# A two-layer hybrid encoder trunk: mixing products in three places, q tiles rotated ahead of their norm's factors, the first output tile's banks taken ahead of the merged tiles

## The diff under test

There are three changes. The five mixing units are no longer made in one place: units 0 and 1 come ahead of the last two turned prep tiles, unit 2 after them, and units 3 and 4 after the scores of the first head pair, on TensorE, VectorE and in the plan. A q tile's rotary part is rotated as soon as its values are there, and the norm's factors are multiplied in afterwards. The first output tile's two banks are taken after the first merged unit; two places in the ring are skipped later, while these banks are held.

```diff
@@ -212,6 +212,7 @@
 PREPS = len(S_TILES) + len(P_TILES)
 SPREADS = CACHE_TILES + PT_
 
+MIXES = [(0, 1), (2,), (3, 4)]
 S_SPANS = [(0, 512), (512, 512), (1024, 64)]
 S_TRANS = [(0, 4), (4, 4), (8, 1)]
 HEAD_PAIRS = HEADS // 2
@@ -301,14 +302,23 @@
             ring.close(u)
         for j, last in enumerate((L["v_half"], L["v"][-1], L["u_half"], L["u"][-1])):
             slots.used(w[2 + j], last)
-        prep(L["s_preps"], S_TILES, range(1, len(S_TILES) + 2))
-        L["mix"] = [ring.add("mix_out") for _ in range(5)]
+        L["mix"] = []
+
+        def mix(tiles):
+            L["mix"] += [ring.add("mix_out") for _ in tiles]
+
+        prep(L["s_preps"], S_TILES, range(1, len(S_TILES)))
+        mix(MIXES[0])
+        prep(L["s_preps"], S_TILES, range(len(S_TILES), len(S_TILES) + 2))
+        mix(MIXES[1])
         L["s_steps"] = steps = [{} for _ in range(HEAD_PAIRS)]
         for n in range(HEAD_PAIRS + 2):
             if n >= HEAD_PAIRS:
                 prep(L["p_preps"], P_TILES, [n - HEAD_PAIRS])
             if n < HEAD_PAIRS:
                 steps[n]["s"] = [ring.add("s_exp") for _ in S_SPANS]
+            if n == 0:
+                mix(MIXES[2])
             if 1 <= n <= HEAD_PAIRS:
                 steps[n - 1]["t"] = [ring.add("pt_dve"), ring.add("pt_act"), ring.add("pt_dve")]
             if n >= 2:
@@ -326,11 +336,25 @@
                 steps[n - 3]["o"] = ring.add("o_out")
         slots.used(L["wq"], L["p_preps"][-3]["up"][1])
         slots.used(L["wkv"], L["p_preps"][-1]["up"][1])
-        L["mt"] = {k: ring.add("merged_out") for k in MERGED}
+        L["mt"] = {KT: ring.add("merged_out")}
+        if len(ring.units) % 2:
+            ring.skip()
+        first = ring.open("wo_added")
+        first_tile = [first, ring.place(first.freed)]
+        for k in MERGED[1:7]:
+            L["mt"][k] = ring.add("merged_out")
+        for _ in first_tile:
+            ring.skip()
+        for k in MERGED[7:]:
+            L["mt"][k] = ring.add("merged_out")
+        for u in first_tile:
+            ring.close(u)
         L["w_o"] = [slots.load(dmas=2) for _ in range(4)]
         if len(ring.units) % 2:
             ring.skip()
-        L["wo"] = {m: [ring.add("wo_added", with_last=h > 0) for h in range(2)] for m in W_O_ORDER}
+        L["wo"] = {W_O_ORDER[0]: first_tile}
+        for m in W_O_ORDER[1:]:
+            L["wo"][m] = [ring.add("wo_added", with_last=h > 0) for h in range(2)]
         for j, n in enumerate(L["w_o"]):
             slots.used(n, L["wo"][W_O_ORDER[2 * j + 1]][1])
 
@@ -1491,18 +1515,21 @@
                                             rs[rows, nope].unsqueeze(2).to_broadcast([rows.stop, HEADS, NOPE]), ALU.mult)
                     if t["what"] == "q":
                         xr = x[:, :, NOPE:QK]
-                        link(dve.tensor_tensor(xr, xr, rs[:, rope].unsqueeze(2).to_broadcast([P, HEADS, ROPE]), ALU.mult))
-
-                        turned = raw[:, L["wq"] % 2, 2 * HEADS * QK:2 * HEADS * QK + HEADS * ROPE]
-                        parts = (turned.rearrange("p (h c) -> p h c", h=HEADS), rot[:, :, :])
-                        for e in range(2):
-                            ins = dve.tensor_tensor(parts[e], xr,
-                                                    trig_q[:, tile, e, :].unsqueeze(1).to_broadcast([P, HEADS, ROPE]), ALU.mult)
-                        link(ins)
-                        h = ROPE // 2
-                        dve.tensor_tensor(xr[:, :, 0:h], parts[0][:, :, 0:h], parts[0][:, :, h:ROPE], ALU.subtract)
-                        ins = dve.tensor_tensor(xr[:, :, h:ROPE], parts[1][:, :, 0:h], parts[1][:, :, h:ROPE], ALU.add)
+                        ins = dve.tensor_tensor(xr, xr, rs[:, rope].unsqueeze(2).to_broadcast([P, HEADS, ROPE]), ALU.mult)
                     ins.then_inc(tile_normed, 1)
+
+                def q_rotated(t):
+
+                    xr = tm[:, t["seq"] % 4, :, NOPE:QK]
+                    turned = raw[:, L["wq"] % 2, 2 * HEADS * QK:2 * HEADS * QK + HEADS * ROPE]
+                    parts = (turned.rearrange("p (h c) -> p h c", h=HEADS), rot[:, :, :])
+                    for e in range(2):
+                        ins = dve.tensor_tensor(parts[e], xr,
+                                                trig_q[:, t["tile"], e, :].unsqueeze(1).to_broadcast([P, HEADS, ROPE]), ALU.mult)
+                    link(ins)
+                    h = ROPE // 2
+                    dve.tensor_tensor(xr[:, :, 0:h], parts[0][:, :, 0:h], parts[0][:, :, h:ROPE], ALU.subtract)
+                    link(dve.tensor_tensor(xr[:, :, h:ROPE], parts[1][:, :, 0:h], parts[1][:, :, h:ROPE], ALU.add))
 
                 def preps_run(todo, steps, between=lambda n: None):
                     for n in steps:
@@ -1513,6 +1540,8 @@
                             prep_asked(todo[n])
                         if 1 <= n <= len(todo) and not early:
                             prep_normed(todo[n - 1])
+                        if n < len(todo) and todo[n]["what"] == "q":
+                            q_rotated(todo[n])
                         between(n)
 
                 def v_affine(n):
@@ -1530,26 +1559,29 @@
                 preps_run(L["s_preps"], range(1, len(S_TILES) + 2), v_affine)
 
 
-                for g2 in range(4):
+                def mix_taken(g2):
+
                     u = L["mix"][g2]
                     filled(dve, u)
-                    for e in range(2):
-                        g = 2 * g2 + e
-                        dst = ug[:, 0:PT_, g * GDIM:(g + 1) * GDIM]
-                        ins = dve.scalar_tensor_tensor(
-                            out=dst, in0=ps[:, u.bank, e * 256:(e + 1) * 256].rearrange("p (t d) -> p t d", t=PT_),
-                            scalar=gT[:, G_BS + GROUPS * l + g:G_BS + GROUPS * l + g + 1], in1=dst, op0=ALU.add, op1=ALU.mult)
+                    if g2 < 4:
+                        for e in range(2):
+                            g = 2 * g2 + e
+                            dst = ug[:, 0:PT_, g * GDIM:(g + 1) * GDIM]
+                            ins = dve.scalar_tensor_tensor(
+                                out=dst, in0=ps[:, u.bank, e * 256:(e + 1) * 256].rearrange("p (t d) -> p t d", t=PT_),
+                                scalar=gT[:, G_BS + GROUPS * l + g:G_BS + GROUPS * l + g + 1], in1=dst,
+                                op0=ALU.add, op1=ALU.mult)
+                    else:
+                        for g in range(GROUPS):
+                            dst = ug[DEC:P, PT_, g * GDIM:(g + 1) * GDIM]
+                            ins = dve.scalar_tensor_tensor(
+                                out=dst, in0=ps[DEC:P, u.bank, g * GDIM:(g + 1) * GDIM],
+                                scalar=gT[DEC:P, G_BS_S + GROUPS * l + g:G_BS_S + GROUPS * l + g + 1], in1=dst,
+                                op0=ALU.add, op1=ALU.mult)
                     ins.then_inc(S["mix_out"], 1)
-                u = L["mix"][4]
-                filled(dve, u)
-                for g in range(GROUPS):
-                    dst = ug[DEC:P, PT_, g * GDIM:(g + 1) * GDIM]
-                    ins = dve.scalar_tensor_tensor(
-                        out=dst, in0=ps[DEC:P, u.bank, g * GDIM:(g + 1) * GDIM],
-                        scalar=gT[DEC:P, G_BS_S + GROUPS * l + g:G_BS_S + GROUPS * l + g + 1], in1=dst,
-                        op0=ALU.add, op1=ALU.mult)
-                ins.then_inc(S["mix_out"], 1)
-
+
+                for g2 in MIXES[0] + MIXES[1]:
+                    mix_taken(g2)
 
                 dve.wait_ge(v_stored, 16 * (l + 1))
                 for n in range(HEAD_PAIRS + 2):
@@ -1562,6 +1594,9 @@
                             ins = dve.tensor_reduce(mx[:, 4 * (n % 2) + e:4 * (n % 2) + e + 1], bank(u, cols=w), AX.X, ALU.min)
                         link(ins)
                         dve.tensor_reduce(nm[:, n % 4, 0:1], mx[:, 4 * (n % 2):4 * (n % 2) + 3], AX.X, ALU.min).then_inc(nm_ready, 1)
+                    if n == 0:
+                        for g2 in MIXES[2]:
+                            mix_taken(g2)
                     if 1 <= n <= HEAD_PAIRS:
                         m = n - 1
                         for j in (0, 2):
@@ -2074,27 +2109,30 @@
                 pe.wait_ge(raw_loaded[L["wkv"] % 2], slots.landed[L["wkv"]])
                 emptied(pe, L["ct"][2])
                 emptied(pe, L["ct"][3])
-                preps_run(L["s_preps"], range(1, len(S_TILES) + 2))
-
-
+                def mix(g2):
+
+                    u = L["mix"][g2]
+                    free(u)
+                    if g2 < 4:
+                        for e in range(2):
+                            g = 2 * g2 + e
+                            ins = pe.matmul(ps[:, u.bank, e * 256:(e + 1) * 256].rearrange("p (t d) -> p t d", t=PT_),
+                                            wsT[:, g, :], gv[:, 0:PT_, g * GDIM:(g + 1) * GDIM], start=True, stop=True)
+                    else:
+                        for g in range(GROUPS):
```

(25 more changed lines are left out.)

## The program it belongs to

```python
def hybrid_layer(x, pos, ckv_past, kr_past, p):
    z = rms_norm(x, p['g_mix']) @ p['w_in']
    q_lat, c_kv, k_r, u, v = jnp.split(z, SPLITS, axis=-1)
    q = (rms_norm(q_lat, p['g_q_lora']) @ p['w_q_up']).reshape(B, S, N_HEADS, QK_HEAD)
    q_nope = rms_norm(q[..., :QK_NOPE], p['g_qn'])
    q_rope = apply_rope(rms_norm(q[..., QK_NOPE:], p['g_qr']), cos[:, None, :], sin[:, None, :])
    ...
    o_att = block_causal_attention(q, k, v_att, pos, kpos)      # 8 heads
    # gMLP: u * (W_s v + b), one masked 128x128 W_s for each of 8 groups
    o_gm, v_rows = spatial_gating(u, v, p['gm_ln_g'], p['gm_ln_b'], p['gm_w_s'], p['gm_b_s'])
    merged = jnp.concatenate([rms_norm(o_att, p['g_out_att']).reshape(B, S, ATTN_WIDTH),
                              rms_norm(o_gm, p['g_out_gm']).reshape(B, S, GMLP_WIDTH)], axis=-1)
    x = x + merged @ p['w_o']
    h2 = rms_norm(x, p['g_ffn'])
    return x + (jax.nn.silu(h2 @ p['w_gate']) * (h2 @ p['w_up'])) @ p['w_down'], c_kv, k_r, v_rows
```

## Where the time went without the edit

| | before |
|---|---|
| median of 3 runs | 1406.43 us (1401.91 to 1406.65) |
| profiled execution: time, span | 1408.31 us, 1406.5 us |
| TensorE busy | 1349.6 us (96%) |
| VectorE, GpSimd, ScalarE busy | 912.5, 855.4, 600.2 us |
| granted TensorE clock, mean | 0.983 of full speed |

### Profiler output for the unedited kernel

One profiled execution on the slowest core, in us unless ns is written; L12 is line 12 of the kernel. 1 busy time (PEld: TensorE's weight loads), 2 busy tenths in 40 slices (PEclk: granted clock), 3 DMA queues, 4 the chain that ended last, 5 costly groups with the idle time before them and its releaser, 6 DMA issues.

```text
span 1406.5 us, 25387 instructions
## 1 busy us (share of the span) xinstructions
PE 1349.6 (96%) x9462; PEld 1245.9 (89%) x9462; DVE 912.5 (65%) x1490; ACT 600.2 (43%) x956; POOL 855.4 (61%) x452
## 2 busy tenths in 40 slices
PE   8999989989999999999999989989899999999998
PEld 7885667989999999999988656779899999999997
DVE  3456567586676767676736465756876666666664
ACT  6237476353333333333432455763433333333331
POOL 2445247377777777777654534455687777777771
PEclk9999999999999999999999999999999999999999
DMA  7200022122333222222412000221122223223221
GB/s 231 83 16 15 1 60 61 31 61 85 92 91 92 89 90 90 90 89 89 130 61 68 11 5 1 61 61 54 41 87 91 89 90 90 91 89 91 91 85 68
DMA packets 138593, 102.35 MB, mean 73 GB/s; under 512 B 8988, under 2 KB 125152, under 8 KB 138528
## 3 DMA queue, kind: packets, MB, share of 16 engines
q1 hardware_dynamic: 135864, 100.46, 23.6%
q10 hardware_dynamic: 2664, 1.02, 0.3%
HBM read 98.10 MB, written 3.36 MB: 72 GB/s over the span
## 4 chain that ended last, share of the span: by engine, by line
PE 84%; DVE 8%; ACT 2%; issue 2%; POOL 2%; DMA 1%; ACTq 0%; SPq 0%; DVEq 0%
PE ps L2234 34%; PE ps L1932 9%; PE ps L1933 9%; PE ps L1936 9%; PE ps L1878 4%; PE ps L1915 3%; PE ps L1917 3%; PE ps L1916 3%; PE ps L2175 2%; PE ps L2155 2%; POOL rs L761 2%; PE ps L2039 2%; PE ps L2045 1%; PE ps L2132 1%; DVE hs_lo L1330 1%
## 5 line engine op out<-in xcount | busy, mean ns | idle before, releaser
L761 POOL TENSOR_TENSOR rs<-ms,mhalf 128x8 f32<-128x8 f32 (+5 forms) x66 | 139.7, 2120 | 196.8 <-DVE ms L1468 78.9
L861 POOL TENSOR_TENSOR w_lo<-raw,w_hi 128x1024 fp32r<-128x1024 f32 x132 | 229.8, 1768 | 42.4 <-ACT w_hi L1281 39.7
L1703 DVE TENSOR_REDUCE raw<-raw 128x512 f32<-128x1024 f32 x184 | 230.5, 1254 | 0.5
L861 POOL TENSOR_TENSOR w_lo_a<-raw,w_hi_a 128x512 fp32r<-128x512 f32 x88 | 179.6, 2053 | 69.9 <-ACT w_hi_a L1281 69.9
L1932 PE MATMUL ps<-act_hi,w_hi 128*128 128x288 f32 x704 | 196.6, 294 | 3.5 <-issue 3.5
L1933 PE MATMUL ps<-act_lo,w_hi 128*128 128x288 f32 x704 | 196.9, 295 | 0.0
L1665 DVE TENSOR_TENSOR xT<-ps,xT 128x576 f32<-128x576 f32 x192 | 142.2, 750 | 46.9 <-PE ps L1936 46.8
L2234 PE MATMUL ps<-t_hi,w_hi 128*128 128x288 f32 x528 | 157.8, 299 | 7.4 <-DVE side L1728 6.2
L2234 PE MATMUL ps<-t_lo,w_hi 128*128 128x288 f32 x528 | 157.3, 298 | 0.0
L2234 PE MATMUL ps<-t_hi,w_lo 128*128 128x288 f32 x528 | 157.0, 297 | 0.0
L754 POOL TENSOR_TENSOR w_lo<-raw,w_hi 128x2048 fp32r<-128x2048 f32 (+1 forms) x21 | 93.4, 4452 | 97.8 <-ACT w_hi L929 97.8
(11 more groups left out here) (245 smaller groups left out, 3473.1 us busy)
## 6 DMA issues: line engine op xcount, KB each, us to landing
raw<-in_w_gate SPq DMA_DIRECT2D x88, 256.0 KB, 3.7
raw<-in_w_up SPq DMA_DIRECT2D x88, 256.0 KB, 3.6
raw<-in_w_down SPq DMA_DIRECT2D x20, 1024.0 KB, 4.9
raw<-in_w_in SPq DMA_DIRECT2D x9, 1024.0 KB, 5.2
raw<-in_w_o SPq DMA_DIRECT2D x16, 512.0 KB, 5.5
x_tm<-in_x_prompt SPq DMA_DIRECT2D x4, 512.0 KB, 4.9
raw<-in_w_down SPq DMA_DIRECT2D x8, 256.0 KB, 3.5
out_y_prompt<-x_tm SPq DMA_DIRECT2D x8, 256.0 KB, 2.2
```

Source lines behind the costliest of these rows:

```text
L761: pool.tensor_tensor(rs[:, c:c + n], ms[:, c:c + n], mhalf[:, 0:n], ALU.pow).then_inc(rs_ready, 1)
L861: pool.tensor_tensor(lo[:, k, cols], src, hi[:, k, cols].bitcast(F32), ALU.subtract).then_inc(lo_split, 1)
L1703: dve.tensor_reduce(raw[:, 2, j * Q:(j + 1) * Q], added(a, b), AX.X, ALU.add).then_inc(sums_added, 1)
```

## Expected

TensorE was taken as busy without a gap in input projection and feed-forward, but waiting on short VectorE, GpSimd and ScalarE chains in attention. 3.6 + 2.5 + 1.0 = 7.1 us a layer, 14 us for two, gave 1392 us, range 1384 to 1400.

## Timing with the edit

The edit saved 1.2% of the run time.

Over 20 runs each, the kernel took 1408.2 us before (median, 1401.9 to 1411.9) and 1388.8 us after (1385.8 to 1404.4). The ratio is 0.9882, 95% interval 0.9865 to 0.9899, so 1.2% faster, some 16.6 us (1408.2 x 0.0118).

What follows compares the result with a forecast made beforehand.

Steps and rivals of the forecast that it cites:

- The mixing term: Attention, mixing products: two pairs fill TensorE's wait for norms, the rest follows the first scores; first turning 3.6 us earlier.
- the two pairs: Two of the four large pairs of mixing products, 2.46 us, fill TensorE's wait for the last key tiles' norms.
- The rival it named: Attention: VectorE delays the second softmax and key tiles' norms, closed gaps reopen, 1407 us; within 0.5% had chance 0.11.
- The rotation term: Attention, q tiles: rotating during GpSimd's root takes 1.29 us off the chain three times a layer; 2.5 us counted.
- That second point: The next q tile's values come from ScalarE only 0.4 us before they were read, so not all rotation savings count.
- that discount: Three rotations of 1.29 us count as 2.5 us: TensorE busy 25.01 of 30 us, ScalarE's values late.
- The banks term: First output tile: waits for one low part instead of three, starts some 1.3 us sooner; 1.0 us a layer lasts.
- the later low parts: First output tile: these pace it after its earlier start, so 1.0 of some 1.3 us should last.

## Review

### Why the prediction was right about the sum, and wrong in its terms

The forecast was 1392 us, between 1384 and 1400; measured were 1388.8 us. It was a sum of three terms a layer, 3.6 + 2.5 + 1.0 = 7.1 us, for the mixing products, the rotation and the output tile's banks. The traces show 7.1 us in layer 1 and 10.3 us in layer 2, but made up otherwise.

**The main cause** is that two of TensorE's waits, ahead of the first scores and ahead of the output projection, were filled or cut, that work left the way to the first softmax, and that TensorE then ran what follows these waits at its full clock. The mixing products bring most: with only them moved, the kernel took 0.992 of the time before (interval 0.9885 to 0.9955), and the stretch from the first turned key tile to the second head pair's turned probabilities fell from 35.72 and 37.34 us in the two layers to 31.37 us in both. With only the banks taken ahead the ratio was 0.9932 (0.9897 to 0.9968), with only the rotation moved 0.9987 (0.9957 to 1.0016). The three add up to 1.6% where the whole change measured 1.2%; the intervals are too wide to read anything into the difference.

**The mixing term (3.6 us) was sound in its mechanism and wrong in its size.** The prediction let two pairs of products fill the wait for the last key tiles' norms and moved the last units behind the first scores. From the first turned key tile to the first turned probabilities layer 1 measured 32.54 us before and 28.05 after, so 4.5 us; to the second pair's probabilities the gain is 4.35 us in layer 1 and 5.97 in layer 2. What was missing is the clock: the mixing matmuls had run at 0.79 of it in layer 1 and, with the turning ahead of them, at 0.61 in layer 2. With useless turnings in the same waits and nothing moved, the stretch fell by 1.6 and 3.2 us, and the 16 large matmuls of layer 1 from 4.92 to 3.65 us. Filling the wait with the two pairs themselves gave 1.73 us more, and the move behind the first scores 0.99 us. So the moves alone are worth 2.7 us a layer (2.9 to the first turned probabilities of layer 1), less than the 3.6: the two pairs were priced at 2.46 us, half of the 4.92 that the 16 took at a mean granted clock of 0.74, and take 1.8 us (half of 3.65) at 1.00.

**The rival it named came in part, and was small.** It was that VectorE, with the mixing reads in another place, delays the second softmax and every closed gap opens again. VectorE's reads of the last mixing unit (1.72 us) now stand on the chain ahead of the second pair's maxima. But in layer 1 the first pair's turning came 4.49 us sooner and the second pair's 4.35 us, so they cost 0.14 us there.

**The rotation term (2.5 us) was too large.** It took three rotations of 1.29 us off the chain and kept 2.5 us of them, since TensorE was mostly busy and ScalarE's values come late. That second point was borne out: VectorE now waits 0.85 us for ScalarE ahead of the last q tile's sums. The step that failed was to leave GpSimd out of that discount. The rotation left the chain, but GpSimd's root of the q tile (3.27 us), its copy (0.35 us) and the key tile's root (2.05 us) run one after another and became the chain. The stretch from the second pair's turned probabilities to the turned seventh tile of the prompt's prep fell from 46.70 to 45.36 us, 1.34 us in each layer. In layer 1 the next stretch then took 7.60 us at a granted clock of 0.78, where it had taken 6.04 us at 1.00 in the kernel before. That the rotation caused this is not shown: without it the same stretch took 7.6 us in five of ten layers, with it in three of four.

**The banks term (1.0 us) was the worst.** That the later low parts, made by VectorE, pace the tile (so that only 1.0 of 1.3 us would last) was the step that failed. The tile starts 1.42 us sooner, as foreseen (4.31 to 2.89 us after the sample's merged tile is read). But its first 24 matmuls weren't paced by VectorE at all. They had run at a mean granted clock of 0.66 after a wait of 2.46 us, and run at 1.00 after a wait of 1.03 us: 4.96 us against 3.40. So the term is 3.0 us. With the start left where it was and the wait filled with repeated turnings, the matmuls took 3.40 us too. The loss isn't certain: in the eight layers traced with the late start and nothing filled, the matmuls took 3.4 us in two.

Added up for both layers: moved work 2 x (1.73 + 0.99 + 1.34 + 1.42) = 11.0 us, clock kept 1.6 + 3.2 + 1.6 + 1.5 = 7.9 us, clock lost in layer 1 in the stretch behind the rotation 1.6 us, together 17.3 us. That the forecast sum equals layer 1's 7.1 us is luck: there the moves gave 5.5 us (2.7 for the mixing, 1.3 for the rotation, 1.4 for the banks), and 3.2 us of clock won and 1.6 lost, none of them forecast, made up the rest.

The Trainium skill, "TensorE: Matmul & The Clock Gate", Part 1, says that a gate lets through all or half of TensorE's clock pulses by how busy the engine has lately been. The traces agree: the output tile's matmuls of 288 columns went at 0.24 us each after the long wait, the lower level (1.2 GHz), and at 0.13 us after the short one, the upper (2.4 GHz).

What stays open is what decides whether a wait costs the clock. The traces hold one execution of each kernel. In them the wait ahead of the first scores cost it in all six layers in which it was left as it was, that ahead of the output tile in six of eight. The 20 runs of the kernel before spread over 10 us, those of the changed kernel over 19 us.

### What to carry to other kernels

A wait of TensorE is to be priced twice: by its length, and by what the matmuls behind it take at the granted clock that the trace shows for them. Where matmuls behind a wait take twice the usual time, try idle turnings in that wait first; if the stretch shortens though its start doesn't move, the gain to be had is clock, and useful work put there can bring both. Look at the same stretch in several traces before believing it: here one of the two ran at full clock in two of eight layers with its wait unfilled. When a step is taken off a chain through several engines, look for what the next engine does in that time: here, with the roots on GpSimd in the way, 1.34 of the 2.5 us expected were won.

### What the runs showed of the hardware

The same wait doesn't always cost the clock. In the kernel before, TensorE waited 2.09 us ahead of the same tile in both layers, and what followed ran at 1.00 in layer 1 (6.04 us) and at 0.78 in layer 2 (7.60 us). The Trainium skill, "TensorE: Matmul & The Clock Gate", Part 1, says that one kernel measures different numbers of matmuls at the low clock, from run to run, at its start. The traces show such a spread inside the kernel: the output tile's first 24 matmuls, behind the same 2.46 us wait, took 4.83 to 4.96 us in six layers and 3.4 us at 1.00 in two. The last output tiles, behind the same 1.8 us wait, ran at 0.71 and then 0.96 before and at 1.00 after.

A low clock can also last while TensorE is busy. With the mixing products alone moved, it stayed at 0.51 for 18.0 us in which TensorE's records show it busy throughout; a turning of four tiles took 0.85 us there instead of 0.44. From the score groups to the sample's merged tile that execution took 51.7 us in layer 2 and 43.4 us in layer 1, a loss above what any part of the change brings in one layer. With the rotation alone moved, the same part stayed at 0.51 for 21.0 us.
